# Pooling maps placed between the third and the fourth group of query projections

### Which function is being tuned?

```python
h = rmsnorm(x, norm1_g) * (1 + sc1) + sh1
z = jnp.einsum('btd,de->bte', h, w_in)
q, k, v, pu, su, sv, gates = jnp.split(z, IN_SPLITS, axis=-1)
ya = attn_prompt(q, k, v, attn_sink)
# pooling branch: trailing means over 2, 4, 8, 16 frames minus the frame, then a 128 x 128 map per group
    d = (win_sum / cnt - uf[:, POOL_STATE:, c0:c1]).astype(u_ext.dtype)
    outs.append(jnp.einsum('btc,cd->btd', d, pool_w[gi]))
yb = jnp.concatenate(outs, axis=-1) * pool_scale
yc = spatial_gate(...)
merged = (sigmoid(ga) * (ya @ w_o_attn) + sigmoid(gb) * (yb @ w_o_pool) + sigmoid(gc) * (yc @ w_o_sgu))
x = x + g1 * (merged @ w_out)
h2 = rmsnorm(x, norm2_g) * (1 + sc2) + sh2
f, new_conv = conv_ffn(h2, conv_prefix, ffn_w_up, ffn_conv_w, ffn_conv_b, ffn_w_down)
x = x + g2 * f
```

### Which lines change?

The loop over the pooling maps becomes a function of its own, on TensorE and on ScalarE. TensorE calls it after the third of the four weight slots of queries (`m == 2`), ScalarE before it copies out query group 6; both called it after the last query group before. What each instruction reads and writes, and the order in which weights are loaded, are as they were.

```diff
--- before.py
+++ after.py
@@ -568,6 +568,12 @@
                 w_done(w, pe_full, key)
                 if m == 1:
                     sgu(i)
+                if m == 2:
+                    pool_maps(i)
+
+        def pool_maps(i):
+            l = UNITS[i][0]
+            T = tiles_of(UNITS[i])
             for gi in range(4):
                 for t in T:
                     lo, hi = t.mix
@@ -993,14 +999,19 @@
             act.e.activation(out=rs6[:, 0:6], in_=rs6[:, 0:6], func=AF.Exp, scale=-0.5).then_inc(*a_rs.inc((i,)))
             h2(99)
             for f in range(KT):
+                if f == 6:
+                    pool_maps(i)
                 for t in T:
                     lo, hi = t.mix
                     key = ("q", i, f, t.j)
                     act.wait_ge(*pe_full.at(key))
                     act.e.activation(out=qT[:, f, lo:hi], in_=psum[bank_of[key]][:, 0:hi - lo], func=AF.Copy,
                                      scale=0.125).then_inc(*a_q.inc((i, f, t.j)))
+
+        def pool_maps(i):
+            l = UNITS[i][0]
             for gi in range(4):
-                for t in T:
+                for t in tiles_of(UNITS[i]):
                     lo, hi = t.mix
                     key = ("yb", i, gi, t.j)
                     act.wait_ge(*pe_full.at(key))
```

### Where does the old version spend its time?

The page is one execution under the profiler, slowest core; times in us unless marked ns, Lnnn a source line. Parts: engine busy times, 40 slices in busy tenths (PEclk is TensorE's granted clock), DMA queues, the critical chain, the costliest instruction groups (busy, mean ns, idle before and its releaser), DMA issues.

```text
span 4412.4 us, 85151 instructions; the slowest of 8 cores (4400.0 to 4412.4 us)
## 1 busy us (share of the span) xinstructions
PE 4259.0 (97%) x28752; PEld 2545.5 (58%) x28752; DVE 2538.0 (58%) x5153; ACT 2092.0 (47%) x4254; POOL 460.2 (10%) x875
## 2 busy tenths in 40 slices
PE   5889999998999999999999999999999999999998
PEld 3456556564555555555555555555555665555665
DVE  5556555465566556556555655655664576565564
ACT  3644544454464454445444444544544455454353
POOL 1111011111101010001001001000100110100110
PEclk9999999999999999999999999999999999999999
DMA  9589668689756475455555547556664665565664
GB/s 184 104 145 156 113 111 134 109 141 158 143 101 102 85 156 101 84 99 101 92 94 101 99 86 156 99 92 129 116 101 82 116 107 96 102 103 92 124 110 90
DMA packets 158816, 497.49 MB, mean 113 GB/s; under 512 B 22464, under 2 KB 46976, under 8 KB 158400
## 3 DMA queue, kind: packets, MB, share of 16 engines
q0 software_dynamic: 125424, 454.22, 60.8%
q1 hardware_dynamic: 32976, 37.84, 2.9%
HBM read 928.58 MB, written 17.78 MB: 214 GB/s over the span
## 4 chain that ended last, share of the span: by engine, by line
PE 89%; DMA 4%; DVE 3%; ACT 2%; issue 2%; SPq 1%; POOL 0%; DVEq 0%; ACTq 0%; POOLq 0%
PE ps L677 27%; PE ps L501 25%; PE ps L717 14%; PE ps L812 5%; PE ps L774 5%; PE ps L794 5%; PE ps L544 2%; DMA sb_wbuf<-wl 2%; PE ps L655 1%; DMA sb_wbuf<-wada 1%; DMA sb_x<-xTp 1%; DVE sb_G L1256 1%; PE ps L660 1%; PE ps L493 1%; PE ps L558 1%
## 5 line engine op out<-in xcount | busy, mean ns | idle before, releaser
L677 PE MATMUL ps<-sb_h,sb_wbuf 128*128 128x384 bf16 (+3 forms) x8096 | 1277.2, 319 | 22.3 <-ACT sb_dT L1007 10.6
L501 PE MATMUL ps<-sb_h,sb_wbuf 128*128 128x384 bf16 (+5 forms) x7872 | 1250.6, 315 | 23.1 <-ACT sb_G L1115 8.9
L677 PEld LDWEIGHTS ps<-sb_h,sb_wbuf 128*128 128x128 bf16 x8096 | 778.1, 97 | 511.7 <-issue 37.4
L501 PEld LDWEIGHTS ps<-sb_h,sb_wbuf 128*128 128x128 bf16 x7872 | 741.7, 97 | 487.3 <-issue 44.0
L1454 DVE SCALAR_TENSOR_TENSOR sb_wk<-ps,sb_sm,sb_wk 128x384 f32<-128x384 f32 (+1 forms) x1012 | 601.7, 595 | 504.4 <-ACT sb_wk L1077 449.5
L1604 POOL DMA_DIRECT2D sb_wbuf<-wl x816 | 430.9, 530 | 3720.3 <-PE ps L677 986.8
L717 PE MATMUL ps<-sb_G,sb_wbuf 128*128 128x384 bf16 (+2 forms) x4048 | 668.7, 320 | 7.2 <-DVE sb_x L1470 4.5
L1077 ACT ACTIVATE sb_wk<-ps,sb_sm 128x384 f32<-128x384 f32 (+1 forms) x506 | 285.2, 565 | 676.7 <-PE ps L677 651.4
L717 PEld LDWEIGHTS ps<-sb_G,sb_wbuf 128*128 128x128 bf16 x4048 | 376.9, 98 | 278.6 <-issue 67.0
L1115 ACT ACTIVATE sb_G<-ps 128x384 bf16<-128x384 f32 (+2 forms) x576 | 252.3, 462 | 480.4 <-PE ps L501 452.4
L1023 ACT ACTIVATE sb_h<-ps 128x512 bf16<-128x512 f32 (+1 forms) x410 | 220.3, 589 | 287.8 <-PE ps L620 125.4
(11 more groups left out here) (140 smaller groups left out, 3218.6 us busy)
## 6 DMA issues: line engine op xcount, KB each, us to landing
sb_wbuf<-wl POOLq DMA_DIRECT2D x816, 512.0 KB, 6.2
sb_wbuf<-wada POOLq DMA_DIRECT2D x48, 512.0 KB, 8.8
sb_x<-xTp SPq DMA_DIRECT2D x22, 768.0 KB, 21.5
yT<-sb_x SPq DMA_DIRECT2D x20, 768.0 KB, 11.9
sb_x<-xTp SPq DMA_DIRECT2D x2, 512.0 KB, 21.7
yT<-sb_x SPq DMA_DIRECT2D x2, 512.0 KB, 3.5
sb_eb<-eb POOLq DMA_DIRECT2D x1, 768.0 KB, 25.5
sb_sm<-smalls SPq DMA_DIRECT2D x2, 344.0 KB, 12.9
```

Of the source, the lines that this page charges most:

```text
L501: ins = pe.e.matmul(ps[:, 0:hi - lo], lhsT=wv(w)[:, k, c0:c0 + 128], rhs=HB[i % 2][:, k, 2 + lo:2 + hi], start=k == 0, stop=k == KT - 1)
L677: ins = pe.e.matmul(ps[:, 0:hi - lo], lhsT=wv(w)[:, k, c0:c0 + 128], rhs=HB[i % 2][:, k, 2 + lo:2 + hi], start=k == 0, stop=k == KT - 1)
```

### How fast was the old version?

| | |
|---|---|
| median of 3 runs | 4438.03 us (4419.5 to 4803.54) |
| the profiled execution's own time | 4414.09 us |
| span in the trace (slowest core) | 4412.4 us |
| TensorE matmul busy | 4259.0 us, 97% |
| VectorE / ScalarE / GpSimd busy | 58% / 47% / 10% |
| share of TensorE in the chain that ended last | 89% |
| granted TensorE clock, mean | 0.993 |

### What was predicted before the run?

TensorE, busy 97% of the span, sets the time. Waits of 12.7 us go, less 1.5 us for new ones: about 11 us gained, 4427 us from 4438 or 4403 from 4414; taken between them 4416 us, range 4400 to 4442.

### Did it help?

Change in run time: +0.6%.

The changed kernel takes 4448.5 us (median of all 13 runs), the kernel before 4438.0 us (median of all 14). The change makes the kernel slower: ratio 1.006, 95% interval [1.0041, 1.008], about 27 us. In a later repetition of the comparison the ratio was 1.0061 [1.0037, 1.0085].

A forecast was written before the change was run, and what follows sets the result against it.

The forecast's parts named there:

- a gain of about 11 us: Whole kernel: 12.7 us of TensorE's waits at projection phase ends go, with 1.5 us allowed for small new waits.
- within 2% of the time before: Whole kernel: chance 0.97 for a time within 2%, 0.01 for faster and 0.02 for slower by over 2%.
- the old waits for ScalarE's pooling copies: End of projection phases: TensorE's waits, 10.6 us before the up projection and 2.1 us before the first gates, go.
- the query groups behind the maps would hardly wait for the banks of pooling results: Four query groups after pooling: ScalarE empties a bank in 0.49 us, groups take 1.3 us; first waits 0 to 0.1 us.
- the pooling inputs are ready: Moved pooling matmuls: VectorE makes their inputs ahead of what the gating matmuls one weight slot earlier wait for.
- 1.5 us is enough for all new waits: Whole kernel: allowance of 1.5 us for small new waits, set against 12.7 us of waits that go.
- The way to a slower kernel that the prediction named: First query groups wait for banks and late weight loads eat the rest: some 20 us more, 4458 us; no separate chance.
- its row for them: 5.9 us: Up projection: weight loads taken to be already late by 5.9 us in one up projection.
- its time of 4416 us: Whole kernel: time taken between 4427 us, from the measured 4438 us, and 4403 us, from the profiled 4414 us.

### Why was the prediction wrong?

The prediction was a gain of about 11 us; the kernel lost about 27 us (ratio 1.006, [1.0041, 1.008]). That stays within 2% of the time before, as forecast, but on the other side of it.

The main cause: TensorE writes its results into eight PSUM banks in a ring, and the ring hands the moved pooling matmuls (the maps) the banks of the last four gating results (`sgu`), of which VectorE empties only one each 1.26 us, as it copies a result out and multiplies it before it takes the next. TensorE waited 25 to 29 us for VectorE, by core, in 30 to 33 waits of up to 1.4 us. With everything computed, the maps in the same place and VectorE only emptying four banks before it multiplies, these waits vanished and the kernel took 4406 to 4419 us, beside 4423 and 4427 us for the kernel before the change. The same order of VectorE without the moved maps gave a ratio of 0.9984 [0.9963, 1.0006].

Below, the stage is the work from the last gating matmul to the next phase, its time summed over the kernel's twelve units, as a mean of the cores.

Step by step:

- That the old waits for ScalarE's pooling copies, 12.7 us in all, would go: right. They were gone in the changed kernel, and the version in which VectorE empties four banks first, so that no new waits come, had a stage shorter by as much (151.5 us before, 138.8 us there).
- That the query groups behind the maps would hardly wait for the banks of pooling results: right. In the trace of the changed kernel they follow the maps with no idle time, and so they do in the version without new waits, where the eight maps take only 1.62 us.
- That the pooling inputs are ready: right; no wait of the maps was for them.
- That 1.5 us is enough for all new waits: this is the step that failed; they came to 25 to 29 us. The prediction asked which banks the work *behind* the maps would need, and not which banks the maps *themselves* would be given. Before, eight query groups (10.4 us) stood between the gating matmuls and the maps, as many as there are banks, so every bank had passed through a query group first. After, four groups (5.2 us) do. VectorE needs about 10 us for the eight banks, and the rows for that (a copy of 0.61 us and a multiplication of 0.56 us each) were in the trace of the kernel before. With the maps after six query groups instead of four, one wait of 0.67 us was left in most units, the stage took 150.2 us and the kernel 4424 to 4436 us: fewer banks still to be emptied, less wait.
- A term that the prediction didn't have: the clock. In most units the pauses were followed by a granted clock of 1.2 instead of 2.4 GHz for 3.4 us or more, 28 us more of it over the kernel (90 us against 62 us), and all of that in the stage (37 us against 9 us). An estimate of its price is 14 us, as half of such a stretch is lost; that is an upper bound, since TensorE still waits in a part of some of them. In the version without waits the time at 1.2 GHz was 58 us. The Trainium skill, TensorE: Matmul & The Clock Gate, section "A second HAM failure mode: psum-queue depth-cycling", tells of a kernel whose short pauses between groups while cycling through PSUM banks made the clock go back and forth; the trace agrees, with pauses of 0.75 to 0.94 us.

The parts add up, as an estimate: 27 us of waits, some 5 us because a matmul alone takes 0.32 us where one in a row adds 0.16 us (32 times), 14 us for the clock, less 12.7 us saved, is 33 us; the stage grew by 33 to 34 us (151.5 us before, 184.5 and 185.6 us in two profiles of the change). The timed runs grew by about 27 us. The profiled execution of the kernel before, at 4414 us, was its fastest, so that profiles set side by side show more than the timed runs do; what else lies between the two figures was not traced to one place.

The way to a slower kernel that the prediction named, query groups that wait for their banks and weight loads that then come late, did not come: the waits of the up projection for its weights were 4.7 us on core 1, 5.3 us before. It also misread its row for them: 5.9 us was the sum of nine waits of at most 0.8 us each, not the delay of one up projection. And its time of 4416 us, 22 us below the measured 4438 us for a gain of 11 us, was a middle between two starting points; the higher one was the median of three runs that reached 4804 us.

With the multiplication left out, the changed kernel came only some 4 us below the kernel before (4415 to 4428 us), though VectorE had less to do than in the version that empties four banks first (4406 to 4419 us). Its stage was 5.6 us longer (144.4 against 138.8 us), and the pooling matmuls account for it: VectorE freed a bank each 0.86 us there, against 0.55 us within each four, so the matmuls in the last gating banks still came late, in part by pauses too short for the list of waits, which has 2.0 us. From the start of the matmul before the maps to the start of the one behind them, summed over the units, it was 25.6 us, against 19.7 us. What stays open is the rest of the difference between the two versions, some 6 us outside the stage, from three and five runs.

### What carries over to other kernels?

When work is moved within a ring of buffers, ask two things: who waits for the buffers that it will hold, and who still holds the buffers that it will get. The second is read from the emptying engine's pace (its time per bank, all instructions between two copies counted) against the time of the groups between. Where TensorE waits for such an engine, it should empty first and do its further work after: here that turned a loss of 27 us into a gain of about 16 us (medians of five runs, and of two of the kernel before). Where nobody waited for it, in the kernel before the change, the same order gave nothing that could be told.

### What was not expected of the hardware?

- Short pauses cost more than their length here: three pauses of under 1 us were followed by 3.4 us at 1.2 GHz, which cost 1.45 us more (6.81 against 5.36 us for four query groups). Not every unit had such a stretch; in units with two full tiles the changed kernel's stage took 15.2 or 15.3 us without one and 16.1 to 17.1 us with one of 3.4 us. With one wait of 0.67 us instead of three, the time at 1.2 GHz was 59 us over the kernel, no more than the 62 us of the kernel before.
- On VectorE, a copy and the multiplication that needs its result, in turn, took 1.26 us a pair. Four copies and then their four multiplications took 3.98 us from one round's start to the next's, 1.0 us a pair. Saved are the pause behind each result that the next instruction needs (0.17 us) and 0.06 us a copy (0.55 instead of 0.61 us).
